# A two-layer encoder trunk: gating unit reordered, its bias and gain moved; pool mixer sums by one scan

### Which function is being tuned?

```python
h = RMSNorm_pre(x) * (1 + scale) + shift
a, g_a, u, v_b, g_b, q, k, v_c, g_c, z_lr, g_m = split(h @ w_in)
# A: trailing mean over w = 2, 4, 8, 16 positions in the four groups of 128 channels, minus the token
d   = (cs[t + 1] - cs[t + 1 - w]) / min(w, pos + 1) - a     # history: 15 rows (zeros for the prompt)
y_a = (d @ pool_w[g]) * pool_scale * silu(g_a)
new_hist = last 15 rows of a
# B: on chunks of 128 positions (64 for the sample), four groups of 128 channels
vn  = (v - mean(v)) * rsqrt(var(v) + eps) * norm_g
s   = tril(w_s[g]) @ vn + b_s[g]                            # bias per position
y_b = u * s * silu(g_b)                                     # vn of the sample is an output too
# C: gated linear attention; then m = sum_i sigmoid(gm_i) * (y_i @ w_oi); x = x + gate * RMSNorm(m @ w_out)
```

### Which lines change?

The shifted adds become one running-sum scan per unit: the state adds the new column and subtracts the one w back; its last column is carried by GpSimd to the same group's next block. The sample block is put second and has buffers of its own. The last two small products move behind the first two v tiles. In stage B, ScalarE writes the normalised v straight to bf16; gain and bias are applied behind the s product by one VectorE operation, the bias product and the ScalarE copy of s are gone, and u is made before s. VectorE and ScalarE no longer wait for the stores of the pool rows before stage B.

```diff
+        AORD = (0, 4, 1, 2, 3)
 # pe_A, act_A, dve_A
-                bi, g = divmod(it, 4)
+                bi, g = AORD[it // 4], it % 4
 # pe_A / pe_B
+                elif it < 18:
+                    pe_A_y(pe, l, it)
...
+                if t in (0, 1):
+                    pe_A_y(pe, l, 18 + t)
...
+                b = fill(pe, "main", ("B.u", l, it), ("B.t", l, it))
+                mm8(pe, banks[b][:, 0:Wd], lambda k: wu[:, k, gs], lambda k: hT[:, k, c0:c0 + Wd]).then_inc(...)
                 if g == 0:
                     pe.wait_ge(*at("B.vn", l, tl[-1]))
                 b = fill(pe, "main", ("B.s", l, it), ("B.s", l, it))
                 for i, t in enumerate(tl):
                     R = TILES[t][1]
-                    o = banks[b][:, i * 128:i * 128 + R]
-                    pe.matmul(o, lhsT=vnb[0:R, t, gs], rhs=WT[0:R, g, 0:R], start=True, stop=False)
-                    ins = pe.matmul(o, lhsT=ones_b[0:1, :], rhs=sgub_b[0:1, g * 128:g * 128 + R], start=False, stop=True)
+                    ins = pe.matmul(banks[b][:, i * 128:i * 128 + R], lhsT=vnb[0:R, t, gs], rhs=WT[0:R, g, 0:R],
+                                    start=True, stop=True)
-                b = fill(pe, "main", ("B.u", l, it), ("B.t", l, it))
-                mm8(pe, ...)                                   # u, after s
 # act_B
-            act.wait_ge(*at("A.pool", l, 4))
+            act.wait_ge(*at("A.full.o", l, 3))
+            act.wait_ge(*at("A.y", l, 19))
...
+                    act.wait_ge(*at("B.nmr", l, t))
+                    act.activation(out=vnb[0:R, t, :], in_=banks[bank("B.v", l, t)][0:R, :], func=AF.Identity,
+                                   scale=st[0:R, 8:9], bias=st[0:R, 9:10]).then_inc(*ev("act_B", "B.vn", l, t))
...
-                act.activation(out=ssb[it % 2][:, 0:Wd], in_=banks[bank("B.s", l, it)][:, 0:Wd],
-                               func=AF.Copy).then_inc(*ev("act_B", "B.s", l, it))
 # dve_A
-                    while sh < w:
-                        dst = tA[nt % 3]
-                        nt += 1
-                        dve.tensor_tensor(out=dst[:, lo:15 + Wd], in0=src[:, lo:15 + Wd], in1=src[:, lo - sh:15 + Wd - sh],
-                                          op=ALU.add).then_inc(*ev("dve_A", "A.sum", l, it, sh))
...
+                    if bi == 4:
+                        dve.tensor_reduce(out=carry[:, 4 + g:5 + g], in_=ab[:, 16 - w:16], op=ALU.add, ...)
+                        first = carry[:, 4 + g:5 + g]
+                    elif bi == 0:
+                        first = 0.0
+                    else:
+                        dve.wait_ge(*at("A.carry", l, bi - 1, g))
+                        first = carry[:, g:g + 1]
+                    dve.tensor_tensor_scan(out=src[:, 0:Wd], data0=ab[:, 16:16 + Wd], data1=ab[:, 16 - w:16 - w + Wd],
+                                           initial=first, op0=ALU.add, op1=ALU.subtract).then_inc(
+                        *ev("dve_A", "A.sum", l, it))
 # dve_B
-            dve.wait_ge(*at("A.pool", l, 4))
-            dve.wait_ge(*at("A.full.o", l, 4))
+            dve.wait_ge(*at("small", l))
...
-                    dve.tensor_scalar(out=v[0:R, :], in0=pv[0:R, :], scalar1=st[0:R, 6:7], scalar2=st[0:R, 8:9],
-                                      op0=ALU.subtract, op1=ALU.mult).then_inc(*ev("dve_B", "B.vt", l, t))
+                    dve.scalar_tensor_tensor(out=st[0:R, 9:10], in0=st[0:R, 6:7], scalar=-1.0, in1=st[0:R, 8:9],
+                                             op0=ALU.mult, op1=ALU.mult).then_inc(*ev("dve_B", "B.nmr", l, t))
...
+                dve.scalar_tensor_tensor(
+                    out=ss.rearrange("p (n i) -> p n i", i=R),
+                    in0=banks[bank("B.s", l, it)][:, 0:Wd].rearrange("p (n i) -> p n i", i=R),
+                    scalar=sgug_c[:, g:g + 1],
+                    in1=sgub_bc[:, g * 128:g * 128 + R].unsqueeze(1).broadcast_to([128, n, R]),
+                    op0=ALU.mult, op1=ALU.add).then_inc(*ev("dve_B", "B.s", l, it))
 # pool: the multiply by the gain (16 per layer) goes, and before it comes
+        def pool_A(pool, l):
+            for it in range(20):
+                bi, g = AORD[it // 4], it % 4
+                if bi < 3:
+                    pool.wait_ge(*at("A.d", l, it))
+                    pool.tensor_copy(out=carry[:, g:g + 1], in_=tA[it % 2][:, 511:512]).then_inc(
+                        *ev("pool_A", "A.carry", l, bi, g))
+                    pool.tensor_copy(out=abuf[g][:, 0:16], in_=abuf[g][:, 512:528]).then_inc(
+                        *ev("pool_A", "A.tail", l, bi, g))
```

More of the change, by code:

```diff
@@ L216, in emit_program @@
         glag_bc = rc([128, 256], F32)
-        sgub_b = rc([1, 512], BF16)
+        sgub_bc = rc([128, 512], F32)
+        sgug_c = rc([128, 4], F32)
         wa2a = rc([128, 512], F32)
@@ L243, in emit_program @@
         r = Region(arena, MT_O, CO_O)
-        abuf = [r([128, 527], F32) for _ in range(4)]
-        tA = [r([128, 527], F32) for _ in range(3)]
+        abuf = [r([128, 528], F32) for _ in range(4)]
+        abS = [r([128, 80], F32) for _ in range(4)]
+        tA = [r([128, 512], F32) for _ in range(2)]
+        carry = r([128, 8], F32)
         dT = [r([128, 512], BF16) for _ in range(4)]
@@ L254, in emit_program @@
         vnb = r([128, 17, 512], BF16)
-        vt = [r([128, 512], F32) for _ in range(2)]
+        vs = r([128, 512], F32)
         ssb = [r([128, 512], F32) for _ in range(2)]
@@ L448, in pe_A, with pe_A_y @@
                         *ev("pe_A", "A.full.g", l, it))
[L449 to L461, removed]
+                elif it < 18:
+                    pe_A_y(pe, l, it)
+        def pe_A_y(pe, l, it):
+            bi, g = AORD[it // 4], it % 4
+            c0, Wd, tl = BLOCKS[bi]
+            pe.wait_ge(*at("A.d", l, it))
+            if it == 0:
+                pe.wait_ge(*at("poolw", l))
+            b = fill(pe, "main", ("A.y", l, it), ("A.y", l, it))
+            pe.matmul(banks[b][:, 0:Wd], lhsT=pool_wb[:, g, :], rhs=dT[it % 4][:, 0:Wd], start=True,
+                      stop=True).then_inc(*ev("pe_A", "A.full.y", l, it))
+            if bi in (3, 4) and g == 3:
+                ab = abuf if bi == 3 else abS
+                b = fill(pe, "main", ("A.o", l, bi), ("A.orow", l, bi))
+                for gg in range(4):
+                    ins = pe.transpose(out=banks[b][0:15, gg * 128:(gg + 1) * 128],
+                                       in_=ab[gg][:, Wd + 1:Wd + 16], identity=ident_f)
+                ins.then_inc(*ev("pe_A", "A.full.o", l, bi))
         def pe_B(pe, l):
@@ L467, in pe_B @@
                 c0, R = TILES[t]
-                b = fill(pe, "main", ("B.v", l, t), ("B.vt", l, t))
+                b = fill(pe, "main", ("B.v", l, t), ("B.vn", l, t) if t < 16 else ("B.vs", l))
                 mm8(pe, banks[b][0:R, :], lambda k: hT[:, k, c0:c0 + R], lambda k: wv[:, k, :]).then_inc(
                     *ev("pe_B", "B.full.v", l, t))
+                if t in (0, 1):
+                    pe_A_y(pe, l, 18 + t)
             pe.wait_ge(*at("WT", l))
-            pe.wait_ge(*at("sgub", l))
             pe.wait_ge(*at("w", l, "u"))
@@ L478, in pe_B @@
                 gs = slice(g * 128, (g + 1) * 128)
+                b = fill(pe, "main", ("B.u", l, it), ("B.t", l, it))
+                mm8(pe, banks[b][:, 0:Wd], lambda k: wu[:, k, gs], lambda k: hT[:, k, c0:c0 + Wd]).then_inc(
+                    *ev("pe_B", "B.full.u", l, it))
                 if g == 0:
@@ L693, in act_A @@
                     continue
-                bi, g = divmod(it, 4)
+                bi, g = AORD[it // 4], it % 4
                 c0, Wd, tl = BLOCKS[bi]
                 if s == 0:
+                    ab = (abuf if bi < 4 else abS)[g]
                     if it == 0:
                         act.wait_ge(*at("A.zero", l, 3))
[L699 to L702, removed]
+                    if bi in (1, 2, 3):
+                        act.wait_ge(*at("A.tail", l, bi - 1, g))
                     act.wait_ge(*at("A.full.a", l, it))
-                    act.activation(out=abuf[g][:, 15:15 + Wd], in_=banks[bank("A.a", l, it)][:, 0:Wd],
+                    act.activation(out=ab[:, 16:16 + Wd], in_=banks[bank("A.a", l, it)][:, 0:Wd],
                                    func=AF.Copy).then_inc(*ev("act_A", "A.copied", l, it))
@@ L712, in act_A @@
                     act.wait_ge(*at("A.full.o", l, bi))
-                    if bi == 4:
-                        act.wait_ge(*at("A.pool", l, 3))
+                    if bi == 3:
+                        act.wait_ge(*at("A.pool", l, 4))
                     act.activation(out=orow[0:15, :], in_=banks[bank("A.o", l, bi)][0:15, :], func=AF.Copy).then_inc(
@@ L718, in act_B @@
         def act_B(act, l):
-            act.wait_ge(*at("A.pool", l, 4))
-            for t in range(NTILE):
+            act.wait_ge(*at("A.full.o", l, 3))
+            act.wait_ge(*at("A.y", l, 19))
+            for _, s, t in steps(NTILE, (1, 0)):
```

(95 more changed lines are left out.)

27 lines of the change are left out of this document (10 added, 17 removed).

### What did one profiled run look like?

The page is one execution under the profiler, slowest core; times in us unless marked ns, Lnnn a source line. Parts: engine busy times, 40 slices in busy tenths (PEclk is TensorE's granted clock), DMA queues, the critical chain, the costliest instruction groups (busy, mean ns, idle before and its releaser), DMA issues.

```text
span 1819.3 us, 28813 instructions; the slowest of 8 cores (1795.4 to 1819.3 us)
## 1 busy us (share of the span) xinstructions
PE 1635.1 (90%) x9064; PEld 799.2 (44%) x9064; DVE 913.2 (50%) x1677; ACT 688.3 (38%) x1599; POOL 319.5 (18%) x329
## 2 busy tenths in 40 slices
PE   3359899999987999999995888999998999999997
PEld 1134434455543444444443343445554444444443
DVE  1388552356653344444478865335665444444455
ACT  0372222366751322222287322336665322222244
POOL 2000130033421101100044004002343101010035
PEclk9669878899988999999998889999998999999998
DMA  9960230300057716133095310330005404042155
GB/s 150 218 126 1 25 50 1 47 1 1 2 98 105 88 19 82 22 37 48 8 252 188 53 22 4 50 47 1 1 2 93 59 1 51 9 59 30 18 178 204
DMA packets 103526, 111.50 MB, mean 61 GB/s; under 512 B 7818, under 2 KB 92298, under 8 KB 103376
## 3 DMA queue, kind: packets, MB, share of 16 engines
q0 software_dynamic: 84592, 61.19, 26.3%
q1 hardware_dynamic: 18788, 48.49, 8.1%
HBM read 151.06 MB, written 19.78 MB: 94 GB/s over the span
## 4 chain that ended last, share of the span: by engine, by line
PE 77%; DVE 7%; issue 6%; ACT 4%; DMA 4%; POOL 1%; another core or an unknown queue 1%; DVEq 0%; ACTq 0%; POOLq 0%; SPq 0%
PE bank L346 68%; DMA arena<-ada_w 3%; PE bank L568 2%; DVE arena L997 1%; DVE arena L956 1%; PE bank L486 1%; PE bank L545 1%; DVE arena L1039 1%; PE bank L547 1%; PE bank L485 1%; ACT arena L667 1%; DVE arena L960 1%; PE bank L553 1%; PE bank L582 1%
## 5 line engine op out<-in xcount | busy, mean ns | idle before, releaser
L346 PE MATMUL bank<-arena 128*128 128x512 bf16 (+3 forms) x7296 | 1443.7, 359 | 49.5 <-DMA arena<-ada_w 41.0
L346 PEld LDWEIGHTS bank<-arena 128*128 128x128 bf16 (+2 forms) x7296 | 642.6, 100 | 799.0 <-issue 167.1
L1173 DVE TENSOR_TENSOR arena<-bank,arena 128x512 f32<-128x512 f32 (+1 forms) x240 | 142.7, 598 | 318.0 <-PE bank L346 302.9
L844 ACT ACTIVATE arena<-bank 128x512 f32<-128x512 f32 (+1 forms) x240 | 125.1, 522 | 440.1 <-DVE arena L1180 215.2
L1291 POOL TENSOR_SCALAR arena<-arena 128x256 bf16<-128x256 f32 x120 | 108.6, 922 | 44.5 <-DVE arena L1129 44.5
L1337 POOL TENSOR_TENSOR arena<-arena 128x1024 f32<-128x1024 f32 (+1 forms) x34 | 79.9, 2350 | 153.6 <-DVE arena L1213 134.2
L1264 POOL DMA_DIRECT2D arena<-w_in x22 | 19.6, 893 | 481.8 <-PE bank L346 481.8
L1073 DVE TENSOR_TENSOR arena<-arena,bank 128x512 bf16<-128x512 bf16 (+1 forms) x80 | 46.0, 593 | 80.1 <-ACT bank L750 80.1
L418 PE MATMUL bank<-arena 128*128 128x128 bf16 (+1 forms) x272 | 28.4, 269 | 55.8 <-ACT arena L683 47.4
L750 ACT ACTIVATE bank<-bank 128x512 f32<-128x512 f32 (+1 forms) x80 | 39.4, 508 | 99.9 <-PE bank L346 99.9
L1249 POOL DMA_DIRECT2D arena<-w_oa x8 | 6.1, 764 | 376.4 <-PE bank L346 376.4
(11 more groups left out here) (125 smaller groups left out, 1389.3 us busy)
## 6 DMA issues: line engine op xcount, KB each, us to landing
arena<-w_in POOLq DMA_DIRECT2D x22, 1024.0 KB, 18.1
arena<-xin SPq DMA_DIRECT2D x32, 512.0 KB, 13.6
arena<-ada_w POOLq DMA_DIRECT2D x12, 1024.0 KB, 22.8
arena<-w_in POOLq DMA_DIRECT2D x24, 512.0 KB, 15.8
x1s<-arena SPq DMA_DIRECT2D x16, 512.0 KB, 13.5
arena<-x1s SPq DMA_DIRECT2D x16, 512.0 KB, 6.3
y<-arena SPq DMA_DIRECT2D x16, 512.0 KB, 3.8
arena<-w_oc POOLq DMA_DIRECT2D x8, 512.0 KB, 9.1
```

The source lines that it names most:

```text
L346: ins = pe.matmul(out, lhsT=lhs(k), rhs=rhs(k), start=(k == 0), stop=(k == n - 1))
L844: act.activation(out=gsg[i][:, 0:Wd], in_=banks[bank("M.g", l, dm, bi, i)][:, 0:Wd], func=AF.Sigmoid).then_inc(*ev("act_M", "M.sig", l, dm ...
L1173: dve.tensor_tensor(out=t_, in0=p, in1=gsg[i][:, 0:Wd], op=ALU.mult).then_inc(*ev("dve_M", "M.mul", l, dm, bi, i))
```

### What were the times without the change?

| | before |
|---|---|
| time of the kernel, median of 3 | 1804.39 us |
| the profiled execution: its time / its span | 1821.6 us / 1819.3 us |
| TensorE busy | 1635.1 us (90%) |
| VectorE, ScalarE, GpSimd busy | 913.2, 688.3, 319.5 us |
| share of TensorE in the chain that ended last | 77% |
| granted TensorE clock, by core | 0.928 to 0.945 |
| shifted adds of the pool mixer (L997) | 100, 607 ns each, 60.7 us |
| GpSimd multiply by the gain (L1324) | 32, 1266 ns each, 40.5 us |

### What did the forecast say?

The prediction took the kernel to be bound by TensorE where the change acts; 22 + 14 + 7 = 43 us off 1804.4, less 2 us for new hops, gave about 1763 us, range 1740 to 1784.

### Did it help?

New time over old: 0.9677, so faster.

| | before | after |
|---|---|---|
| time, median of 4 | 1804.24 us | 1746.01 us |
| ratio, 95% interval | | 0.9677 [0.9658, 0.9696] |
| the profiled execution: its time / its span | 1821.6 / 1819.3 us | 1746.22 / 1744.7 us |
| granted clock, by core | 0.928 to 0.945 | 0.944 to 0.955 |
| TensorE busy | 1635.1 us | 1560.9 us |

The kernel is 58 us faster. The profiled execution of before ran 17 us over the median, on cores 0 and 1, whose clock was lower, and one of the four of after took 1807.64 us, with a lower clock on cores 4 to 7, which the ratio leaves out. Stages are therefore compared on core 3, whose clock was 0.943 before and 0.944 after: spans of 1800.2 and 1743.5 us.

What follows compares the result with a forecast made beforehand.

Steps and rivals of the forecast that it cites:

- one-row bias products: Gating unit, both layers: 64 full-width products per layer at 0.17 us and 4 short ones leave TensorE, 22 us in all.
- waits in the pool mixer: TensorE idled 21 us before its small product, mostly for VectorE's difference; one scan replaces up to four adds, saving 14 us.
- waits at the v tiles: TensorE waited 7.4 us for the normalised v; all of that goes, counted as 7 us.
- new hops: 2 us taken off the summed saving as a cost the change adds.
- 1038 ns for a scan: Pool mixer: the time of a scan the kernel already has, used for the one replacing up to four adds.
- the short block in the middle: Pool mixer: sample block second, four short TensorE units meet VectorE still on long ones; with GpSimd carries, 7 us of waits left.
- a late start of VectorE: v tiles: VectorE started late behind the stores of the pool rows, one of two reasons for TensorE's 7.4 us wait.
- GpSimd's multiply in the ring of buffers: v tiles: GpSimd's multiply stood in the buffer ring, the other reason for TensorE's 7.4 us wait.
- the 0.79 in the gating unit: Granted clock there; could move the sum either way: denser TensorE may be granted less, or waits may have cost clock.

### Why was the prediction right in its time and wrong in its parts?

The forecast was 1763 us from three savings: 22 us for the one-row bias products, 14 for waits in the pool mixer, 7 for waits at the v tiles, less 2 for new hops. Measured were 1746 us, inside the range and 17 us below its centre. The first term was too small and two costs were missing; that they partly cancel is luck.

**The main cause: the one-row bias products are gone.** The mechanism was right, the size was the step that missed. The forecast counted 64 wide bias products per layer at the 0.17 us between starts, and left each s product its own 0.17. That treated the two as separate costs. They were one: a 128-row product next to a one-row product takes 0.16 us, among its like 0.055. So 8 x 0.16 became 4 x 0.055, the unit's period (from one s product to the next) fell from 4.74 to 3.68 us, and 32 such units make 34 us. With the one-row products alone put back, the period was 4.73 us again and the kernel 25.8 us slower. The 8 us between are stalls that only the faster TensorE meets at the start of the gating unit: it waits 6.0 instead of 1.5 us for VectorE's product with u and 1.9 us for the sample tile, and is granted 0.98 of the clock there instead of 1.00. So this cause is worth 34 us of TensorE time and 26 of the 58 us measured, the largest single part and not most of it. The gating units as a whole gave 38 us on core 3.

It is the shape, not the number of products, the accumulation or the bias. With the same products made 128 rows high (of zeros), each took 0.055 us and the kernel was only 6.7 us slower than the changed one. With one wide one-row product per unit the change of shape showed alone, about 0.1 us each way, 10.6 us in all. The 0.055 us of like products agrees with what the Trainium skill gives, on the page "TensorE: Matmul & The Clock Gate", section "Back-to-back issue gap", for a single 128-column product (about 56 ns). For a stream of products that each load their weights the same section of the Trainium skill gives about 81 ns; here streams of four and of eight of them took 0.055 us each, so the measurement differs from that. The same page of the Trainium skill, section "Step-by-step: what each phase is for", says that the time to load weights follows the columns and not the rows; the trace agrees, with 91 ns for a one-row load and 97 for a 128-row load. So the load isn't longer. The rows suggest that it isn't hidden behind the product ahead when the shapes differ, since the distance of 0.16 is about a load and a product; that was not tried by itself.

**The pool mixer: right in sum, wrong in reason.** The waits before the small product fell from 21 to 6.1 us, 15 against 14 forecast. The forecast gave that to the scan. With the shifted adds put back and all else kept, the kernel was only 2.5 us slower, which isn't clear of the intervals, and the waits were 10.0 us. The scan took 1269 ns and replaces 2.5 adds of 0.70 on average. The forecast's 1038 ns for a scan was a mean over scans of 512 and of 64 columns; the older scan takes 1225 ns at 512. So some 11 us of waits went with what else changed there: VectorE's copy of the last columns moved to GpSimd, the sample block second, the last products deferred. Which of them did it was not taken apart, but order and deferral are not needed for it: with both undone and everything else kept, the waits were 6.6 us and the kernel was 7.4 us faster. That points to the copy moved to GpSimd, which was not tried alone.

**The new order costs about 7 us, with the deferred products.** The forecast had left 7 us of waits for the short block in the middle. In the profile the cost stood elsewhere, in the gating unit: 92.6 and 93.0 us per layer against 89.2 and 88.9 with order and deferral undone. The times of the two kernels are just clear of each other's intervals. VectorE and ScalarE come later to the v tiles and end them later, TensorE waits 0.94 us for VectorE's work on the sample tile, then 1.86 us, and its next 16 products take 5.04 instead of 3.61 us. Those 1.4 us are the granted clock, 0.93 on average in the stretch against 1.00: with the shifted adds put back, the same two waits were followed by 16 products in 3.61 us at 1.00.

**The v tiles: the wait went, by another road, and part of it came back.** The forecast blamed a late start of VectorE and GpSimd's multiply in the ring of buffers, and took all 7 us as saved. The late start is there, in layer 0 on core 3: VectorE's first statistics came 7.8 us behind the first v product, after 8.06 us of idling for the store of the pool rows, and come 4.9 us behind it after. But the larger part is the pace. Before, VectorE took a v tile every 2.56 us, of which it idled 0.86 for ScalarE; TensorE makes one in 1.73. VectorE waited for GpSimd before one of the 34 tiles. After, it takes a tile every 1.94 us. TensorE's waits for the normalised v fell from 9.7 to 2.6 us in the slowest core's rows, 7 us as forecast, and from 13.6 to 2.6 on core 3, whose clock was higher. In their place stand waits for VectorE's product with u, 0.2 us before, 6.0 after in the slowest core's rows and 4.9 on core 3, a term that the forecast didn't have. Restoring the wait for the pool rows' stores was not tried, and neither was moving the last step of the normalising back to VectorE. Mixer and v tiles together gave 24 us on core 3 (11.8 and 8.8 us, and 1.8 us per layer for the u product that moved), against 14 + 7 forecast.

**The start.** A loss that the forecast had only as "2 us for new hops": the mixer's first product came at 125.3 to 127.6 us on the eight cores, against 121.7 to 124.4. With the two new small loads issued behind those of x the kernel was 4.5 us faster, but not clearly, and the start scatters by as much between runs.

**The clock.** The forecast left open that the 0.79 in the gating unit could move the sum, because the waits may have cost TensorE clock. Most of the 0.79 belonged to the slowest core of one execution: core 3 had 0.96 there in the same execution. But on a small scale the guess was right. On core 3 the stretches from the mixer's first product to stage C, 228 and 225 us long before and 194 and 196 after, had a granted clock of 0.94 and 0.95 before and 0.97 and 0.96 after. If all that time had been work, the missing clock would be 25 us before and 14 after. By this estimate up to 11 us of the gain are clock; the most, because TensorE also waited in it. It is part of the stages' gains above and no experiment separates it.

### What carries over to other kernels?

A small matmul's price is the distance between starts in its own neighbourhood, and it changes when the neighbours do: before taking out a product of odd shape, look what products of one shape cost among themselves, and count that saving for the ones that stay. Where a one-row bias must stay on TensorE, zero rows up to the shape of its neighbours, or one wide product per unit, cost here 6.7 and 10.6 us where alternating cost 25.8. A mean over several shapes is not the price of any of them: read the row by shape before using it as a term. And work deferred past a boundary delays the engines that open the next stage: the waits that it removes have to be weighed against those in the next stage.

### What did the runs show of the hardware?

- A 128-column bf16 product took 0.055 us among 128-row products and 0.16 us alternating with one-row products, while both kinds of weight load took 91 to 97 ns. A single change of shape cost about 0.1 us.
- A running-sum scan over 512 columns took 1269 ns with two float inputs and 1225 ns with a bf16 and a float input; one float add over 526 columns took 698 ns.
- Behind waits of 0.94 and 1.86 us, 16 products took 5.04 us in one kernel (granted clock 0.93 in the stretch 227 to 250 us) and 3.61 us in another (1.00 in 229 to 252 us). The waits in view did not settle the clock.
